# One third of the frames projected ahead of the other two at three stage edges of a streaming encoder

**Trace summary.** How to read it: one execution, slowest core, us unless ns; L and a number is a source line. 1 busy time by engine, 2 the same in 40 slices (tenths; PEclk the granted TensorE clock), 3 DMA queues, 4 the chain that set the end, 5 groups by cost and what they waited for, 6 DMA issues and landing times.

```text
span 3942.0 us, 63284 instructions; the slowest of 8 cores (3917.9 to 3942.0 us)
## 1 busy us (share of the span) xinstructions
PE 3438.1 (87%) x23640; PEld 1911.7 (48%) x23640; DVE 1340.7 (34%) x2690; ACT 1178.6 (30%) x3316; POOL 293.4 (7%) x569
## 2 busy tenths in 40 slices
PE   5599977966999999999996797779669999999994
PEld 3345532523555555555553453336336656665652
DVE  1211124254444444400005318770554444440005
ACT  4311136544222222211104426663542222221111
POOL 1101110000010101011110000000000000000000
PEclk8699988987999999999997895559879999999997
DMA  8978880665656575666667530003644444444347
GB/s 205 176 157 160 160 157 1 124 143 106 109 95 110 92 113 95 108 99 99 99 111 188 130 64 1 1 1 55 161 90 86 82 85 87 82 84 71 65 73 191
DMA packets 155595, 405.52 MB, mean 103 GB/s; under 512 B 18496, under 2 KB 57760, under 8 KB 155040
## 3 DMA queue, kind: packets, MB, share of 16 engines
q0 software_dynamic: 79584, 283.41, 43.8%
q1 hardware_dynamic: 75712, 118.06, 10.9%
HBM read 620.52 MB, written 42.21 MB: 168 GB/s over the span
## 4 chain that ended last, share of the span: by engine, by line
PE 76%; DMA 7%; ACT 6%; DVE 5%; issue 4%; SPq 1%; DVEq 0%; ACTq 0%; POOL 0%; POOLq 0%
PE ps L496 70%; DMA Z<-rs 3%; DMA WT<-w_mod 2%; PE ps L621 2%; ACT H L859 2%; DVE X L1179 2%; ACT X L1101 1%; DMA Z<-xin 1%; PE ps L777 1%; PE ps L776 1%; DVE X L1414 1%; DVE X L1417 1%; PE ps L762 1%; PE ps L644 1%; PE ps L789 1%
## 5 line engine op out<-in xcount | busy, mean ns | idle before, releaser
L496 PE MATMUL ps<-H,WT 128*128 128x512 bf16 (+4 forms) x11520 | 1984.4, 334 | 155.2 <-ACT H L859 143.8
L496 PEld LDWEIGHTS ps<-H,WT 128*128 128x128 bf16 x11520 | 1104.1, 99 | 1001.1 <-issue 190.1
L496 PE MATMUL ps<-X,WT 128*128 128x384 bf16 (+3 forms) x2688 | 465.7, 331 | 0.0
L496 PE MATMUL ps<-Z,WT 128*128 128x384 bf16 (+3 forms) x2304 | 430.7, 341 | 22.6 <-ACT Z L1023 16.3
L496 PEld LDWEIGHTS ps<-X,WT 128*128 128x128 bf16 x2688 | 256.9, 98 | 193.6 <-issue 1.0
L496 PEld LDWEIGHTS ps<-Z,WT 128*128 128x128 bf16 x2304 | 223.6, 99 | 202.2 <-issue 37.8
L868 ACT ACTIVATE H<-ps 128x384 bf16<-128x384 f32 (+3 forms) x96 | 47.9, 499 | 633.1 <-PE ps L496 633.1
L1179 DVE SCALAR_TENSOR_TENSOR X<-H,DER,ST 128x32 f32<-128x32 bf16 (+4 forms) x160 | 68.0, 469 | 377.3 <-ACT ST L851 377.3
L1466 POOL DMA_DIRECT2D WT<-w_up x176 | 93.2, 530 | 1373.6 <-PE ps L496 1373.6
L914 ACT ACTIVATE X<-X 128x386 f32<-128x386 f32 (+3 forms) x156 | 83.3, 534 | 349.0 <-DVE X L1241 348.9
L859 ACT ACTIVATE H<-Z,MODT,DER 128x32 bf16<-128x32 f32 (+5 forms) x320 | 158.3, 581 | 52.2 <-DVE Z L1173 52.2
(11 more groups left out here) (136 smaller groups left out, 2874.0 us busy)
## 6 DMA issues: line engine op xcount, KB each, us to landing
WT<-w_mod POOLq DMA_DIRECT2D x192, 512.0 KB, 10.2
WT<-w_up POOLq DMA_DIRECT2D x176, 512.0 KB, 7.1
WT<-w_down POOLq DMA_DIRECT2D x64, 512.0 KB, 10.0
X<-X SPq DMA_DIRECT2D x256, 85.6 KB, 6.8
WT<-w_in POOLq DMA_DIRECT2D x30, 512.0 KB, 9.3
rs<-X SPq DMA_DIRECT2D x3, 4096.0 KB, 13.9
WT<-w_down POOLq DMA_DIRECT2D x32, 384.0 KB, 7.4
Z<-rs SPq DMA_DIRECT2D x48, 256.0 KB, 5.6
```

The costliest lines, as they stand in the source:

```text
L496: x = h.matmul(out, lhsT=l, rhs=r, start=(first and i == 0), stop=(last and i == n - 1))
```

**Timings so far.**

| what | value |
|---|---|
| median of 3 runs (range) | 3932.18 us (3927.57 to 3934.47) |
| the profiled execution | 3943.57 us |
| span of its slowest core, of all cores | 3942.0 us, 3917.9 to 3942.0 us |
| TensorE busy | 3438.1 us (87%) |
| mean granted clock, all cores | 0.898 to 0.901 |
| VectorE, ScalarE busy | 1340.7 us, 1178.6 us |
| DMA in the stretch 780 to 820 us | share 1.01, 194 GB/s |

**Reference program.**

```python
# per layer i, m is conv_out or attention_out, ending in a projection  y @ w_out  or  o @ w_o
h = modulate(rmsnorm(x, g_norm[i, 0]), sh1, sc1)
x = x + ga1[:, None, :] * rmsnorm(m, g_norm[i, 1])
h = modulate(rmsnorm(x, g_norm[i, 2]), sh2, sc2)
f = (gelu(causal_dwconv(h @ w_up_gate)) * (h @ w_up_value)) @ w_down
xs = x + ga2[:, None, :] * rmsnorm(f, g_norm[i, 3])
# conv module: y = silu(layernorm(dwconv(u)));  m = y @ w_out + b_out
```

**Patch.** At edges 1 and 3 all 16 outputs of the first third, at edge 2 its outputs 11 to 15, are now computed first, and the same weights are loaded a second time for the other two thirds. The blocks of thirds 1 and 2 then follow, and the r and n steps are spread over them by a new `edge_plan` that mixes the steps of two thirds. The layer-norm statistics of the last third are interleaved with the first third's out projections. In the down projection of layer 0 the modulation weights of outputs 10 to 15 now come together after output 10. The core of the diff:

```diff
--- before.py
+++ after.py
+AHEAD = 11
...
+def edge_plan(slots, opens, firsts, tiles):
     out = [[] for _ in slots]
+    end, now, glued = [], 0.0, 0
+    left = {(k, t): list(range(NCH)) for k in "rn" for t in range(3)}
+    ready = {("r", t): 4.0 for t in range(3) if opens[t] == 0}
+    ended = {}
+
+    def blocked(k):
+        return k in firsts and ("n", firsts.index(k)) not in ended
+
+    def run(until):
+        while len(end) < len(slots) and not blocked(len(end)):
+            k = len(end)
+            at = end[-1] if end else 0.0
+            if k in firsts:
+                at = max(at, ended["n", firsts.index(k)] + 1.0)
+            if at + slots[k][0] > until:
+                break
+            end.append(at + slots[k][0])
+            for t in range(3):
+                if opens[t] == len(end):
+                    ready["r", t] = end[-1] + 4.0
+    while any(left.values()):
+        run(now)
+        while glued < len(end):
+            now += slots[glued][1]
+            glued += 1
+            run(now)
+        able = [(k != "n", t, k) for (k, t), rows in left.items() if rows and ready.get((k, t), 1e9) <= now]
+        if not able:
+            times = [x for key, x in ready.items() if left[key] and x > now]
+            if len(end) < len(slots) and not blocked(len(end)):
+                times.append((end[-1] if end else 0.0) + slots[len(end)][0])
+            now = min(times) + 0.01
+            continue
+        _, t, kind = min(able)
+        c = left[kind, t].pop(0)
+        a, b = tiles[t]
+        at = min(len(end), firsts[t])
+        if c == 0:
+            out[at].append(("root" if kind == "r" else "xroot", t, 0))
+        out[at].append((kind, t, c))
+        now += 2 * dve_us(b - a) + (0.4 if t == 2 else 0.0) if kind == "r" else dve_us(b - a)
+        if c == NCH - 1:
+            ended[kind, t] = now
+            if kind == "r":
+                ready["n", t] = now + 7.0
     return out
 
 
@@ -347,9 +377,9 @@
         return self.mods_up(layer, j)
 
     def after_down(self, layer, i):
-        if i < 13:
+        if i < AHEAD - 1:
             return self.mods_down(layer, i)
-        return self.mods_down(layer, 13) + self.mods_down(layer, 14) + self.mods_down(layer, 15) if i == 13 else []
+        return [x for k in range(AHEAD - 1, NCH) for x in self.mods_down(layer, k)] if i == AHEAD - 1 else []
...
-        for i in range(NCH):
-            L.append((("out", i), self.w_out[i], 2048))
+        for again in range(2):
+            for i in range(NCH):
+                L.append((("out", again, i), self.w_out[i], 2048))
-                for i in range(NCH):
-                    L.append((("o", i), self.w_o[i], 2048))
+                for again in range(2):
+                    for i in range(NCH):
+                        L.append((("o", again, i), self.w_o[i], 2048))
...
+            def down(i, again):
+                for p, (c0, c1) in enumerate(PIECES):
+                    L.append((("down", layer, again, i, p), self.w_down[layer, i, :, c0 * 128:c1 * 128], (c1 - c0) * 128))
             for i in range(NCH):
-                for p, (c0, c1) in enumerate(PIECES):
-                    L.append((("down", layer, i, p), self.w_down[layer, i, :, c0 * 128:c1 * 128], (c1 - c0) * 128))
+                down(i, 0)
                 mod(self.after_down(layer, i))
+            if layer == 0:
+                for i in range(AHEAD, NCH):
+                    down(i, 1)
...
-        for e, base, rows, nl, first in (("e1", 30, 16, 7, "up"), ("e2", 30, 44, 2, "kvq"), ("e3", BASE1, 16, 7, "up")):
+        for e, base, rows, first in (("e1", 30, 16, "up"), ("e2", 30, 44, "kvq"), ("e3", BASE1, 16, "up")):
             tl = tiles_from(base)
-            last = range(NCH - nl, NCH)
-            slots = [("L", i, t) for t in (1, 2) for i in last]
-            cost = [(pe_us(rows, tl[t][1] - tl[t][0]), 0.0) for t in (1, 2) for i in last]
-            opens = [0, nl, 2 * nl]
+            if e == "e1":
+                order = [(i, t) for t in (1, 2) for i in range(7)] + [(i, t) for i in (7, 8) for t in (1, 2)]
+                order += [(i, t) for t in (1, 2) for i in range(9, NCH)]
+                opens = [7, len(order) - 7, len(order)]
+            elif e == "e2":
+                order = [(i, t) for i in range(AHEAD, 14) for t in (1, 2)] + [(i, t) for t in (1, 2) for i in (14, 15)]
+                opens = [0, len(order) - 2, len(order)]
+            else:
+                order = [(i, t) for i in range(9) for t in (1, 2)] + [(i, t) for t in (1, 2) for i in range(9, NCH)]
+                opens = [0, len(order) - 7, len(order)]
+            slots = [("L", i, t) for i, t in order]
+            cost = [(pe_us(rows + 1, tl[t][1] - tl[t][0]), 0.0) for i, t in order]
...
-            k, wt = weight((what, i))
+            k, wt = weight((what, 1 if t else 0, i))
-                k, wt = weight(("down", layer, i, p))
+                k, wt = weight(("down", layer, 1 if t and layer == 0 and i >= AHEAD else 0, i, p))
...
         def edge(e, block):
-            base, slots, steps = self.EDGE[e]
+            base, slots, steps, firsts = self.EDGE[e]
             tiles = tiles_from(base)
+            rows = []
             for s, slot in enumerate(slots):
+                n = 0
+                if s in firsts or "V" in (slot[0], slots[s - 1][0]):
+                    x_stats(e, rows, tiles)
+                    rows = []
+                if s in firsts:
+                    late_stat()
+                    n = max([k + 1 for k, step in enumerate(steps[s]) if step[0] == "n" and step[1] == slot[2]], default=0)
+                    x_stats(e, steps[s][:n], tiles)
                 block(slot)
-                if s:
-                    x_stats(e, steps[s - 1], tiles)
+                x_stats(e, rows, tiles)
+                rows = steps[s][n:]
                 late_stat(1 if slot[0] == "L" else 0)
-            x_stats(e, steps[-1], tiles)
+            x_stats(e, rows, tiles)
...
-        def ln_stats(t):
+        def ln_stats(t, chunks, bank):
             a, b = tiles_from(30)[t]
-            for c in range(NCH):
+            for c in chunks:
                 h.wait_ge(*S["lq"]((c, t)))
                 if c == 0:
-                    take(("lsum", t), (S["ln"], ("mu", t)), t)
+                    take(("lsum", t), (S["ln"], ("mu", t)), bank)
                     take(("lsq", t), (S["rstd"], ("lnvar", t)), STB[t])
-                acc(("ls", c, t), PS[t][:, 0:b - a], [(self.ONES[:, :], rows_in(self.Z, t, 30, c))], c == 0, c == NCH - 1)
+                acc(("ls", c, t), PS[bank][:, 0:b - a], [(self.ONES[:, :], rows_in(self.Z, t, 30, c))], c == 0, c == NCH - 1)
-        take(("mods",), (S["modv"], ("evac", 1, 80, 96)), MODB)
+        take(("mods",), (S["modv"], ("evac", 0, 32, 80)), MODB)
...
         use([0, 1, 2, 3])
-        ln_stats(0)
-        ln_stats(1)
-        for t in range(3):
-            if t == 1:
-                late_stat()
-                ln_stats(2)
-            h.wait_ge(*S["zz"](("z", NCH - 1, t)))
-            for i in range(7):
-                proj("out", "out", i, t, 30, self.Z)
-        for i in (7, 8):
-            for t in range(3):
-                proj("out", "out", i, t, 30, self.Z)
-        for i in range(9, NCH):
+        ln_stats(0, range(NCH), 0)
+        ln_stats(1, range(NCH), 1)
+        h.wait_ge(*S["zz"](("z", NCH - 1, 0)))
+        for i in range(NCH):
             proj("out", "out", i, 0, 30, self.Z)
+            ln_stats(2, [i], MODB)
 
         def e1(slot):
             kind, i, t = slot
             if kind == "L":
+                if i == 0:
+                    h.wait_ge(*S["zz"](("z", NCH - 1, t)))
                 proj("out", "out", i, t, 30, self.Z, True)
             else:
                 up(0, i, t, 30, "e1")
         edge("e1", e1)
+        take(("mods1",), (S["modv"], ("evac", 1, 80, 96)), MODB)
         mod(self.after_up(0, 2))
...
-        for i in range(14):
+        for i in range(AHEAD):
             for t in range(3):
                 down(0, i, t, 30)
             if i == 0:
                 h.wait_ge(*S["modv"](("evac", 1, 0, 48)))
             mod(self.after_down(0, i))
-        for i in (14, 15):
+        for i in range(AHEAD, NCH):
             down(0, i, 0, 30)
...
         use([0, 1, 2, 3])
         h.wait_ge(*S["ov"](NSTEP - 1))
-        for i in range(9):
-            for t in range(3):
-                proj("o", "o", i, t, BASE1, self.H)
-        for i in range(9, NCH):
+        for i in range(NCH):
             proj("o", "o", i, 0, BASE1, self.H)
...
-        for t in range(3):
-            for c in range(NCH):
-                if t < 2:
-                    ln_square(c, t + 1)
-                ln_silu(c, t)
-            if t < 2:
-                ln_root(t + 1)
-            if t == 0:
-                h.wait_ge(*S["d_us"]("ust"))
-            for i in range(7):
-                evac_proj("out", i, t, 30, self.X, self.pvc("cbout", i))
```

(83 more changed lines are left out.)

**Predicted.** TensorE was taken as busy except at three edges, where it waits for serial normalising by VectorE and ScalarE. Terms 25 + 31 + 22 + 25 - 12 - 17 = 74 us gave 3860 us, range 3830 to 3902.

**Outcome.** The kernel now needs 0.69% more time.

The change made the kernel slower: 3958.4 us median (3957.8, 3958.4 and 3959.4) against 3930.1 us, a ratio of 1.0069 with a 95% interval of 1.0054 to 1.0085, about 27 us. A fourth run of the changed kernel took 4433.8 us with one half of the chip at a granted clock of 0.78; such runs are left out of every median and ratio here. The profiled execution took 3957.78 us (span 3956.2 us on the slowest core) against 3943.57 us before; that execution of the kernel before took 13 us more than its median, so the two traces differ by less (14 us) than the medians. The mean granted clock of the cores is the same in both traces (0.899 to 0.904 after, 0.898 to 0.901 before).

The account below looks back on a forecast made before the run.

Parts of the forecast that it names:

- layer norm of the last thirds behind projections: Ahead of edge 1: a 16 us wait and some 10 us of thin statistics go, about 25 us gained.
- edge 1: First third's last projection to first read of normalised last third: 208 us in place of 177 + 57, 25 us gained.
- edge 2: First third's last projection to first read of normalised last third: 181 us in place of 161 + 52, 31 us gained.
- edge 3: First third's last projection to first read of normalised last third: 205 us in place of 170 + 57, 22 us gained.
- TensorE waits for first loads, edge 2 and edge 3: Extra weight tiles at 2.7 us per half MB and twelve modulation weights in a row: 17 and 12 us lost.
- from that point about 50 us for the middle: At the edges, once the middle third is ready: about 50 us for its chain, 60 to 66 for the last third.
- the 30 us wait for old rows at edge 1: A 30 us wait said to stand behind the first third's spill, which would now end long before.
- strongest way to slower: All 47 extra loads exposed, 127 us against a gain of 103: 3956 us; slower by over 0.2% given 0.06.

**Why the prediction was wrong.**

The forecast was 3860 us, 70 us faster; the kernel became 27 us slower. That it became slower is the work of the transfers: the 47 extra weight tiles and the crowding of loads around the edges. With the loads near the edges cut to a sixteenth in both kernels, the new order is 41 us faster (3840.3 against 3881.6 us); with real loads it is 28 us slower. The transfers thus cost it about 70 us more than they cost the kernel before. The second loads alone are 43 us of the changed kernel's time (3958.4 to 3915.5 us without most of their bytes, and 3915.5 is 14 us under the kernel before). By edges, with only edge 1 changed the kernel is 7 us faster than before, with edges 1 and 2 it is even with it, and adding edge 3 costs 29 us.

The forecast missed by about 98 us, in two places of unlike size. Its terms for the edges and the layer norm promised a gain of 25 + 31 + 22 + 25 = 103 us ahead of any cost of transfers, and with cheap transfers the order gains 41: 62 us too much. It priced the transfers at 12 + 17 = 29 us, and they cost about 70: 41 us too little. (The two add up to 103 and not 98 us because the times come from different sets of runs and the sum of the forecast was rounded.)

The terms of the sum against the two traces (us, plus is a gain; an edge is counted from the last projection of the first third to TensorE's first read of the last third, less the projections moved into it):

| step | forecast | traces |
|---|---|---|
| layer norm of the last thirds behind projections | +25 | +33 |
| edge 1 | +25 | -17 |
| edge 2 | +31 | +8 |
| edge 3 | +22 | -14 |
| TensorE waits for first loads, edge 2 and edge 3 | -17, -12 | -19, -12 |

The right-hand terms add up to -21 us and the traces differ by 14 us; the rest lies in small differences outside the edges.

**Right in sum: what the first loads cost.** The forecast took a full DMA at 194 GB/s as 2.7 us a tile and lost 17 and 12 us at edges 2 and 3; the traces show 19 and 12. The price of a tile was too low. The modulation tiles ahead of edge 2 now come one in 3.2 us:

```profile
1948.55 0.57 PE L541 MATMUL ps<-SCB,WT 128*128 128x3 bf16 x16 [3.53 <-DMA WT<-w_mod]
...
1967.81 0.57 PE L541 MATMUL ps<-SCB,WT 128*128 128x3 bf16 x16 [1.97 <-DMA WT<-w_mod]
```

Six intervals in 1967.81 - 1948.55 = 19.3 us are 3.2 us each for 1 MB read, 327 GB/s. The Trainium skill ("DMA: Bandwidth & Descriptors", Specifications) gives about 358 GB/s as what HBM grants one core, which would be an estimated 2.9 us a tile; the trace is near it and a little slower. The projections of the first third at edge 3 last 1.4 us a tile, so TensorE waits there too. With the first loads of these weights cut, the sixteen took 25.0 us instead of 37.4.

**Right: the layer norm.** The forecast hid its wait of 16 us and some 10 us of thin statistics behind projections; 33 us came instead of 25.

**Wrong, and the larger miss: "from that point about 50 us for the middle".** The forecast measured an edge from the end of the first third and supposed that the chain of the middle third would take 50 us once that of the first third was out of its way. From the last projection of the middle third to the first block that reads it normalised:

| | edge 1 | edge 2 | edge 3 |
|---|---|---|---|
| before | 82.0 | 81.6 | 73.5 |
| after | 78.0 | 67.6 | 77.8 |
| after, loads near the edges cut | 63.7 | 59.0 | 62.5 |
| before, the same loads cut | 69.1 | 70.6 | 58.5 |

So the chain was not 50 us at any edge, with real loads or with cheap ones. The trace of the kernel before had this interval. At edge 3 it was 73 us, and hardly any of it was waiting for the first third; TensorE and VectorE before, then VectorE after:

```profile
2779.56 3.62 PE L496 MATMUL ps<-H,WT 128*128 128x512 bf16 x16
2856.65 23.36 PE L496 MATMUL ps<-H,WT 128*128 128x512 bf16 x96 [20.41 <-ACT H L859]
...
2793.51 0.75 DVE L1179 SCALAR_TENSOR_TENSOR X<-X,DER,ST 128x512 f32<-128x512 f32 x1 [5.74 <-ACT ST L851]
2844.22 10.15 DVE L1173 TENSOR_TENSOR Z<-X,ST 128x512 f32<-128x512 f32 x16 [2.48 <-ACT ST L851]
```

```profile
2804.16 1.41 DVE L1223 SCALAR_TENSOR_TENSOR X<-X,DER,ST 128x512 f32<-128x512 f32 x2 [60.50 <-ACT ST L897]
2864.39 10.15 DVE L1217 TENSOR_TENSOR Z<-X,ST 128x512 f32<-128x512 f32 x16 [1.93 <-ACT ST L897]
```

VectorE began on the middle third at 2793.5 us, 10 us after the last projection of it ended at 2783.2; in the changed kernel 5 us after (2804.2 against 2799.1). Only those 5 us were to be won, and the new lists of steps gave them back: from VectorE's first step on the middle third to its normalising it takes 2844.22 - 2793.51 = 50.7 us before and 2864.39 - 2804.16 = 60.2 us after, with the same waits for old rows in it (15.1 and 14.4 us). The steps of the last two rows of the middle third now stand behind MLP steps of the first third, and those of five rows of the last third stand ahead of the normalising; the chain of the last third is 3.5 us shorter for it (62.1 instead of 65.6 us). And in both kernels all of the first and middle thirds and nine outputs of the last are projected before that point, so work moved ahead of it brings the end of the edge no nearer. That is why edge 3 takes the same 237 us in both orders when loads are cheap. With the same cuts, the new order had read the last third 34 us earlier at edge 1 (876.95 against 911.21 us) and 46 us earlier at edge 2; 5 of these us were there before the out projections began (598.89 against 603.70 us). So the 41 us are some 29 from the layer norm and edge 1, of which the interval of the table is 5, and some 12 from edge 2.

**Wrong: what the second loads do beside making TensorE wait for weights.** The forecast priced them only as waits for weights, and took the 30 us wait for old rows at edge 1 as the work of the spill of the first third, which would be over. The waits for old rows in the steps of the middle third stayed: 14.2 us before and 14.0 after at edge 1, 15.1 and 14.4 at edge 3. One of each at edge 3, before and after:

```profile
2820.25 0.69 DVE L1187 TENSOR_TENSOR X<-X,Z 128x512 f32<-128x512 f32 x1 [2.92 <-DMA Z<-rs]
```

```profile
2819.67 0.69 DVE L1231 TENSOR_TENSOR X<-X,Z 128x512 f32<-128x512 f32 x1 [2.94 <-DMA Z<-rs]
```

They are gone in both kernels when the prefetch for the next stage is cut as well. What is new are waits in the steps of the first third: 0, 0 and 0.2 us at the three edges before, 13.7, 11.3 and 16.9 us after, and 0, 0 and 0.5 us with the second loads of the changed kernel cut. TensorE, just after it had begun the projections that were to hide the first third's steps:

```profile
2710.69 0.24 PE L541 MATMUL ps<-Z,ONES 128*128 128x194 bf16 x1 [2.92 <-ACT Z L974]
...
2717.16 0.32 PE L541 MATMUL ps<-Z,ONES 128*128 128x194 bf16 x1 [3.14 <-ACT Z L974]
```

A step that nobody was in a hurry for stops TensorE, since its statistics stand in TensorE's list ahead of ready projections and its old rows are late. In windows of 40 us from 2660 us the DMA share was 0.90 and 0.92 and the granted clock 0.85 and 0.83, against a full clock in the stretch of ready projections that follows. With one group of loads after another cut, edge 3 of the changed kernel takes (us; its chain is that of the middle third):

| loads cut | first third | to the last of the middle third | its chain | chain of the last third | sum |
|---|---|---|---|---|---|
| none (the change) | 37.4 | 101.1 | 77.8 | 62.1 | 278.4 |
| second loads | 37.9 | 86.2 | 75.9 | 61.8 | 261.7 |
| and first loads of the attention output | 25.0 | 86.2 | 76.2 | 63.0 | 250.4 |
| and the next stage's | 25.2 | 86.0 | 62.5 | 63.0 | 236.7 |

The second loads cost 15 us of stopped projections, the first loads 12 us. The prefetch for the next stage costs 14 us of the middle third's chain, but that is no part of the loss: the kernel before takes 253.1 us with its real loads and 237.2 us with the same ones cut. Not all of the new waits for statistics are transfers: with the loads cut they are 47.5 us in the new order and 25.9 in the old, so 22 us of them belong to the order and the lists. How much a better list would give back was not tried.

The forecast's strongest way to slower, all 47 loads exposed at 3956 us, came out within 3 us of the time by coincidence: only 25 us of waits for weights were added and not 127, and the gain against them was 41 us and not 103.

**What to carry to other kernels.**

Find the last piece of work that the end of a stage edge really waits for, and measure the interval behind it in the kernel as it is; moving other work that already stood ahead of that point gains only the delay that it had caused there (5 us at edge 3), not its own length. Loading a weight twice is priced twice: against the time for which TensorE uses the tile (1.4 us against 3.2 us of transfer here), and by what the bytes do to smaller transfers that a chain waits for (97 KB of old rows landed after 9.4 instead of 2.7 us). Where an engine takes its list in order, work that is early and not urgent should not stand ahead of work that is ready.

**What the runs showed of the hardware.**

Cutting the prefetch of the next stage's weights (eight up-projection tiles of each layer, keys, values and four of queries) took 42 us off the changed kernel, though TensorE's waits for up-projection, modulation and input weights fell by only 5 us (43.6 to 38.6): VectorE's waits for old rows went from 35.7 us over the three edges to none, and a 256 KB old row at edge 3 landed after 3.2 us instead of 10.8. Those loads cost time by delaying the old rows, not by coming late.

A load of 97 KB landed after 9.4 us beside the second loads of the weights, and after 2.8 us with these cut and all else left, on the same queue. The 192 KB loads of the last third are another matter: 2.6 us before and 7.0 us after, but still 5.1 us in the new order with nearly all weight traffic near the edges gone, so weights explain only a part of that.
